# A decoder layer in which mixer steps are spread anew over the dense work, with compression tokens copied in order of stride

**Profile.** How to read it: one execution, slowest core, us unless ns; L and a number is a source line. 1 busy time by engine, 2 the same in 40 slices (tenths; PEclk the granted TensorE clock), 3 DMA queues, 4 the chain that set the end, 5 groups by cost and what they waited for, 6 DMA issues and landing times.

```text
span 3118.2 us, 55969 instructions; the slowest of 8 cores (3062.7 to 3118.2 us)
## 1 busy us (share of the span) xinstructions
PE 2887.9 (93%) x17568; PEld 1338.8 (43%) x17568; DVE 1578.2 (51%) x3126; ACT 1299.1 (42%) x2337; POOL 573.7 (18%) x1142
## 2 busy tenths in 40 slices
PE   6998899989899989999898998968999899999998
PEld 3444444444454444444444443434444444444443
DVE  3335543464387564345665542656433655556334
ACT  3015610264244566444666521444444654445101
POOL 2001100011022323222221100223322421022000
PEclk9999999999899999999999998989999999999999
DMA  8786763464577455568364222774322522134221
GB/s 200 169 180 175 203 161 87 124 197 133 103 150 158 160 159 148 118 122 160 110 180 136 75 92 69 178 210 119 90 72 74 192 72 76 67 93 166 81 78 61
DMA packets 156997, 405.30 MB, mean 130 GB/s; under 512 B 19592, under 2 KB 75400, under 8 KB 149192
## 3 DMA queue, kind: packets, MB, share of 16 engines
q1 hardware_dynamic: 147512, 355.83, 39.2%
q0 software_dynamic: 9200, 45.90, 10.0%
HBM read 353.65 MB, written 115.39 MB: 150 GB/s over the span
## 4 chain that ended last, share of the span: by engine, by line
PE 69%; DVE 8%; DMA 8%; issue 5%; ACT 5%; SPq 3%; POOL 1%; DVEq 0%; ACTq 0%; POOLq 0%
PE dense L784 33%; PE dense L797 17%; PE aa L990 3%; PE dense L822 3%; PE pp L963 3%; PE dense L852 2%; PE pp L885 2%; PE dense L862 2%; ACT pt L1150 2%; DVE cacc L1224 2%; DMA out<-xs 2%; PE pp L966 2%; DMA mr<-row 1%; PE xp L811 1%; ACT cacc L1054 1%
## 5 line engine op out<-in xcount | busy, mean ns | idle before, releaser
L784 PE MATMUL dense<-hT,w 128*128 128x512 bf16 x5632 | 1343.8, 384 | 25.2 <-DMA w<-w13b 11.4
L784 PEld LDWEIGHTS dense<-hT,w 128*128 128x128 bf16 x5632 | 511.3, 99 | 608.4 <-issue 100.0
L1150 ACT ACTIVATE pt<-pp 128x1024 bf16<-128x1024 f32 (+4 forms) x576 | 477.4, 829 | 487.6 <-PE pp L963 250.0
L1020 ACT ACTIVATE tt<-dense 128x512 f32<-128x512 f32 x352 | 210.0, 597 | 702.4 <-PE dense L784 700.6
L1165 DVE SCALAR_TENSOR_TENSOR tt<-tt,dense 128x512 f32<-128x512 f32 x352 | 240.7, 684 | 366.9 <-ACT tt L1020 366.3
L1186 DVE TENSOR_TENSOR aT<-tt,dense 128x512 bf16<-128x512 f32 x352 | 241.8, 687 | 165.9 <-PE dense L784 153.2
L1196 DVE SCALAR_TENSOR_TENSOR xs<-dense,xs 128x512 f32<-128x512 f32 x256 | 176.3, 689 | 287.4 <-PE dense L797 286.6
L797 PE MATMUL dense<-w2b,aT 128*128 128x512 bf16 x1024 | 283.3, 380 | 0.0
L822 PE MATMUL dense<-hT,w 128*128 128x512 bf16 x1024 | 246.3, 390 | 22.3 <-ACT cacc L1054 18.6
L797 PE MATMUL dense<-w2a,aT 128*128 128x512 bf16 x1024 | 265.0, 381 | 0.0
L1381 DVE TENSOR_TENSOR pt<-pt,mask 128x1024 bf16<-128x1024 bf16 x224 | 144.1, 644 | 197.6 <-ACT pt L1150 190.2
(11 more groups left out here) (167 smaller groups left out, 2753.0 us busy)
## 6 DMA issues: line engine op xcount, KB each, us to landing
w<-w13b SPq DMA_DIRECT2D x154, 512.0 KB, 4.2
xs<-x SPq DMA_DIRECT2D x32, 512.0 KB, 5.6
w2b<-w2b SPq DMA_DIRECT2D x16, 1024.0 KB, 10.6
xm<-xs SPq DMA_DIRECT2D x32, 512.0 KB, 2.7
fm<-stage SPq DMA_DIRECT2D x128, 128.0 KB, 3.7
xs<-xm SPq DMA_DIRECT2D x32, 512.0 KB, 5.2
out<-xs SPq DMA_DIRECT2D x32, 512.0 KB, 3.5
w2a<-w2b SPq DMA_DIRECT2D x14, 1024.0 KB, 7.6
```

What stands on the lines that cost most here:

```text
L784: ins = e.matmul(d[:, :], lhsT=w13[sl][:, 0 if k == "u" else 1, q, :], rhs=hT[:, q, h * 512:(h + 1) * 512], start=(q == 0), stop=(q == 7))
L1020: e.activation(out=t[:], in_=dense[bank[st]][:, :], func=AF.Tanh, scale=0.5).then_inc(*act.inc("tanhed", st))
L1150: e.activation(out=pt[n % 3][0:r, :, c0:c1], in_=pp[0:r, :, c0:c1], func=AF.Exp, scale=SC_N).then_inc(*act.inc("exped", st))
```

**Timings so far.**

| | before |
|---|---|
| median of 3 runs | 3147.32 us |
| profiled execution | 3119.77 us |
| its span on the slowest core | 3118.2 us |
| span of the 8 cores | 3062.7 to 3118.2 us |
| mean granted TensorE clock, 8 cores | 0.974 to 0.983 |
| PE (matmul) busy | 2887.9 us, 93% |
| PEld (weight load) | 1338.8 us, 43% |
| DVE (VectorE) | 1578.2 us, 51% |
| ACT (ScalarE) | 1299.1 us, 42% |
| POOL (GpSimd) | 573.7 us, 18% |
| DMA | 405.30 MB, mean 130 GB/s |

**Task.**

```python
x = x + 0.5 * swiglu(rmsnorm(x), ffn1)        # (16, 2048, 1024), d_ff 2816
h = rmsnorm(x)
y = hybrid_mixer(h)                           # concat of mLSTM (4 heads x 128) and
x = x + y @ w_out                             # native sparse attention (8 heads x 64)
x = x + 0.5 * swiglu(rmsnorm(x), ffn2)
out = rmsnorm(x)

def compress_blocks(x, pe, w1, b1, w2):       # x (B, T, G, 64); blocks of 32 tokens, stride 16
    n_cmp = (T - 32) // 16 + 1                # 127
    idx = arange(n_cmp)[:, None] * 16 + arange(32)[None, :]
    blk = x[:, idx] + pe[:, None, :]
    flat = blk.transpose(0, 1, 3, 2, 4).reshape(B, n_cmp, G, 32 * 64)
    return silu(flat @ w1 + b1) @ w2

# mixer: q, k of the mLSTM pass a causal convolution of width 4 and silu; the mLSTM then
# runs in chunks with a carried state; the attention sums a compressed, a selected
# (top 16 blocks of 64) and a sliding-window (512) branch with gates.
```

**Modification.**

- `mixer_steps`: the costs by which the mixer's steps are placed. mLSTM steps have 1.5 times their old cost ("ma" 2.5 to 3.6 and 2.0 to 3.0, "mb" 1.8 to 2.7), the compression's "ca" steps 3.0 in place of 5.0; the attention's costs stay, so its share of the whole shrinks.
- New steps "ck": VectorE copies the tokens of `kvc` into `kvr`, by residue (8) and block (128); the compression's matmuls then read 127 neighbouring elements instead of every 16th.
- A third buffer for `qpre` and `cacc` (the convolution's).
- Later places in SyncE's queue for the loads of `xm` (12 to 24 entries behind) and of `w2` (12 + 8q to 30 + 20q entries, where the list is one with half steps), and the mLSTM's second load of `mv` and `msig` comes later too.

```diff
         out.append((("cb",), 6.0))
+    out += [(("ck", s, kv), 1.5) for kv in range(2)]
     for kv in range(2):
-        out += [(("ca", s, kv, hc), 5.0) for hc in range(2)] + [(("cc", s, kv), 1.5)]
+        out += [(("ca", s, kv, hc), 3.0) for hc in range(2)] + [(("cc", s, kv), 1.5)]
     out.append((("gap", s, 1), 14.0))
-    out.append((("ma", s, 0), 2.5))
-    out.append((("ma", s, 1), 2.5))
+    out.append((("ma", s, 0), 3.6))
+    out.append((("ma", s, 1), 3.6))
     for t in range(65):
-        out.append((("mb", s, t), 1.8))
+        out.append((("mb", s, t), 2.7))
         if t % 4 == 0 and t:
             if t // 4 < 15:
-                out.append((("ma", s, t // 4 + 1), 2.0))
+                out.append((("ma", s, t // 4 + 1), 3.0))
             out.append((("me", s, t // 4 - 1), 0.4))
...
         row_m = at.alloc("row_m", [4, 512])
-        cacc = [at.alloc(f"cacc{i}", [128, 512]) for i in range(2)]
+        cacc = [at.alloc(f"cacc{i}", [128, 512]) for i in range(3)]
         vst = [at.alloc(f"vst{i}", [128, 4, 130], BF16) for i in range(2)]
...
         at = Arena(nc, wo_off, ar.off)
-        qpre = [at.alloc(f"qpre{i}", [128, 515]) for i in range(2)]
+        qpre = [at.alloc(f"qpre{i}", [128, 515]) for i in range(3)]
         stage = [at.alloc(f"stage{i}", [128, 512], BF16) for i in range(6)]
...
         chid = ac.alloc("chid", [128, 2, 2, 128], BF16)
+        kvr = [ac.alloc(f"kvr{i}", [128, 2, 8, 128], BF16) for i in range(2)]
         ac = Arena(nc, att, cap)
...
         n_dense = n_tt = n_conv = n_st = 0
-        c_held, st_held = [None] * 2, [None] * 6
+        c_held, st_held = [None] * 3, [None] * 6
         freed_by = {"u": "u_used", "v": "product", "y": "added", "wo": "added", "pf": "evacuated", "pg": "evacuated", "pt": "evacuated"}
...
                 if st[3] in CONV:
-                    cslot[st], cslot_free[st] = n_conv % 2, c_held[n_conv % 2]
-                    c_held[n_conv % 2] = ("pc",) + st[1:]
+                    cslot[st], cslot_free[st] = n_conv % 3, c_held[n_conv % 3]
+                    c_held[n_conv % 3] = ("pc",) + st[1:]
                     n_conv += 1
...
                         p = pos["pf", s, b, PAIRS[2 + i // 2][0], i % 2]
-                    later(p + (7 if ff == 0 else 12), "x" if fbs[n + 1][0] == 0 else "xm", fbs[n + 1][1], fbs[n + 1][2], i)
+                    later(p + (7 if ff == 0 else 24), "x" if fbs[n + 1][0] == 0 else "xm", fbs[n + 1][1], fbs[n + 1][2], i)
         for n in range(len(w13_units)):
...
                 else:
-                    later(pos[w2_end(n - 1, q)] + (1 if w2_units[n][0][0] == "p" else 12 + 8 * q), "w2", n, q)
+                    later(pos[w2_end(n - 1, q)] + (1 if w2_units[n][0][0] == "p" else (30 + 20 * q if ("h",) + w2_units[n][1] in pos else 12 + 8 * q)), "w2", n, q)
         for st in plan:
...
                 later(pos["ma", st[1], st[2] - 2] + 1, "mload", st[1], st[2])
+                if st[2] == 2:
+                    later(pos["ma", st[1], 1] + 2, "mvload", st[1], 1)
                 if st[2] % 4 == 0 and st[2] >= 8:
...
                     pe.wait_ge(f"cw1_in{kv}", s)
-                    pe.wait_ge(f"kvc_in{kv}", s)
+                    pe.wait_ge("cmp_step", ("ck", s, kv))
                     for g in range(2):
...
                             ins = e.matmul(pp[:, g, 0:127], lhsT=cw1[kv][:, j, hc * 128:(hc + 1) * 128],
-                                           rhs=kvc[kv][:, g, 2 * j:2 * j + 16 * 126 + 1:16], start=(j == 0), stop=(j == 15))
+                                           rhs=kvr[kv][:, g, j % 8, j // 8:j // 8 + 127], start=(j == 0), stop=(j == 15))
                     ins.then_inc(*pe.inc("scored", st))
...
                             act.wait_ge("conv_staged", old)
-                        if n_in_block(st) < 2:
+                        if n_in_block(st) < 3:
                             act.wait_ge("summed", ("y", 0, s, b, 1, 7, 1))
...
                     e.tensor_scalar(out=cbias_h[:], in0=cbias[:], scalar1=0.5, scalar2=None, op0=ALU.mult).then_inc(*dve.inc("cmp_bias", st))
+                elif k == "ck":
+                    _, s, kv = st
+                    dve.wait_ge(f"kvc_in{kv}", s)
+                    for g in range(2):
+                        ins = e.tensor_copy(out=kvr[kv][:, g], in_=kvc[kv][:, g, :].rearrange("p (c j two) -> p j c two", two=2, j=8)[:, :, :, 0])
+                    ins.then_inc(*dve.inc("cmp_step", st))
                 elif k == "ca":
...
                     sp.wait_ge("convolved", c_held[1])
+                    sp.wait_ge("convolved", c_held[2])
                     if q == 7:
...
                                     ).then_inc(*sp.inc("mdec_in", s, 16))
-                        for m in range(2):
-                            mload(sp, s, m)
-                            mvload(sp, s, m)
+                        mload(sp, s, 0)
+                        mvload(sp, s, 0)
+                        mload(sp, s, 1)
                     else:
...
                         sp.wait_ge("msig_out0", (s, 2))
```

**Effect.** Change in run time: -2.4%.

The change makes the kernel faster: the ratio of its time to that of the kernel before is 0.976, with a 95% interval of 0.9732 to 0.9789.

The account below looks back on a forecast made before the run. TensorE, busy for 93% of the span, was taken to bound the kernel. The terms 40 + 5 + 25 + 20 - 5 gave 85 us, or 2.7%, hence 3060 us, range 3000 to 3125; chance of over 2% faster 0.74.

Parts of the forecast that it names:

- Compression, 40 us for its matmuls: Compression stage on TensorE: 256 matmuls on every 16th element, 60.3 us, would need about 20 us on neighbouring elements; 40 us saved.
- The clock of that stage, 5 us: Compression stage: granted clock is 0.78 of full; with the stage shorter, 5 us gained.
- SyncE's queue, 25 us, from room and later places: Around the second mLSTM, 1950 to 2200 us: wider mLSTM spacing and later xm and w2 loads remove most queue blocks; 25 us.
- The attention squeezed by a tenth, 5 us lost: Attention stage: squeezed by about a tenth, it costs 5 us more in waits for exponentials.
- Third buffer and fewer waits for normalised rows, 20 us: Projections: third cacc buffer shortens 18.6 us of waits; with fewer waits for normalised rows, 20 us gained.
- The rival, that the gaps only move: Sequence 1's attention ends too near its output projection, mt loads wait, second mLSTM's gaps only move; about 3150 us.

**Why the prediction was right, and which of its terms were not.**

The prediction took 85 us, 2.7%, off a median of 3147 us and gave 3060 us. The kernel is 2.4% faster, about 75 us of 3109; in the profiled executions it is 87.5 us. The main cause is the copy that puts the compression's tokens in order: added alone to the kernel before, it brought the time to 3044 to 3049 us, 66 us less, and with it taken out of the change 48 us were lost. This was the prediction's largest term, and it was right in its mechanism. That the sum came out so near is partly luck, since errors in the other terms cancelled. Below, "room" is the higher cost of the mLSTM's steps, which spreads them over more dense work.

- **Compression, 40 us for its matmuls.** Right. The prediction gave 256 matmuls that read every 16th element the price of transposes on neighbouring elements. They fell from 60.3 to 16.9 us.
- **The clock of that stage, 5 us.** Too small. Strided matmuls left the clock at 0.77 and 0.80 for 51 and 59 us, and dense matmuls behind them started 0.43 us apart in place of 0.216 us. These alone lost 14 us, added up behind the eight strided groups. With the copy alone, busy time fell by 63.8 us, 44.6 of them the compression's own, so up to 19 us came from the rest of the matmuls.
- **SyncE's queue, 25 us, from room and later places.** The gaps shrank as forecast, by 23 us from 1950 to 2200 us, and from 56.5 to 19.1 us over the whole second mLSTM. The gain in time failed. The later places brought 9 to 10 us, in intervals that overlap, with the waits for the mLSTM's transposed blocks mt down from 17.6 to 5.2 us. The room took another 10 us out of the second mLSTM's gaps and lost more elsewhere. The wait of 10.8 us for the weights w13b, counted in this step, was already gone with the copy alone; without the later places the change had one of 12.6 us in the first attention, with them 4.9 us.
- **The attention squeezed by a tenth, 5 us lost.** This step failed: the term was mis-sized, and no row stood behind it. With the mLSTM's costs put back, the change took 2999 to 3008 us, so the room costs 34 us net. The idle time before the attention's matmuls was 51.9 us before the change, 82.0 us with the room and 50.3 us with the old one. Of the 31.7 us between the last two, 17.8 are waits for exponentials, the wait that was forecast, and 11.2 are waits for VectorE, which were not. The mLSTM's own waits fell by 14.7 us in exchange.
- **Third buffer and fewer waits for normalised rows, 20 us.** Too small for the buffer, and wrong for the rows. The prediction counted 18.6 us of waits for the convolution's buffer `cacc`, but there were 28.1 us with those of a second projection group. The third buffer is worth 33 us on top of the copy and 25 us in the change, where these waits are 26.6 us with two buffers and 3.6 us with three. The waits for normalised rows, after the first 60 us of the span, were 22.2 us before, 12.4 us with the copy alone and 11.9 us with copy, buffer and places, but 17.7 us in the change: the room added to them.
- **The rival, that the gaps only move.** It came true for the room alone, and in another place than the one named: the gaps went into the attention of both sequences (18.3 and 13.4 us) and not into the mt loads, which waited 6.6 us against 20.6 us before.

In one line, from the steps added one after another: copy -66 us, buffer -33, later places -10, room +34. Each of the last three has some 10 us of uncertainty, from intervals a quarter of a per cent to either side; the 10 us of the places are at its edge, though a second pair of kernels gave the same size.

**What to carry to other kernels.**

Read the time of one matmul against another of the same shape before anything else: 230 against 56 ns told of the strided read, though the busy column said 100%. Two copies of 1.08 us on an engine at half load pay for 11 us of TensorE. Before waits of two traces are compared, look at the longest one of each group: a wait of 11 us at the start was put down to the rows nh in one trace and to ident_b in the other. And room in a fixed interleave is taken from somebody: widening a stage whose waits were 21 us squeezed one whose waits then rose by 32 us, so price the squeezed stage by what its producers need, not by its waits while it had slack.

**What the runs showed of the hardware.**

- A TensorE shown as busy for 50.6 of 51 us can have a granted clock of 0.77, when its matmuls read with a stride; in the change without the copy it was 0.73 over 51 us without a gap. The eight strided groups themselves took 7.53 us each, whether the clock around them was 0.70 or 0.86; the loss falls on the dense matmuls behind them.
- The same matmuls took less time with fewer waits between them. With the third buffer the projection's largest group stood idle 8.8 us in place of 21.6 us, and its 1024 matmuls were busy for 237.4 us in place of 244.9 us, at a granted clock of 0.99 in place of 0.98 from 270 to 700 us. Over the whole kernel 5.1 us of busy time were left of that, and 8.7 us where the buffer was added to the copy alone (2824.1 to 2815.4 us).
